# Gates stage and next layer's modulation: order of loads, size of a norm, and where four chunks are computed

### Which function is being tuned?

```python
for i in range(DEPTH):                                   # DEPTH = 2
    m_l = jnp.split((s_l @ w_mod[i] + b_mod[i])[:, None, :], 6, axis=-1)   # w_mod[i]: 1024 x 6144
    m_c = jnp.split(s_c @ w_mod[i] + b_mod[i], 6, axis=-1)
    h = modulate(rms_norm(x), m[0], m[1])                # per stream
    ...                                                  # projection, attention, mixer_rwkv7
    x = x + m[2] * rms_norm(y, g_post_mix[i])
    h = modulate(rms_norm(x, g_pre_ffn[i]), m[3], m[4])
    f = ec_moe(h, ...)                                   # router softmax, top_k per expert, SwiGLU
    x = x + m[5] * rms_norm(f, g_post_ffn[i])

def mixer_rwkv7(...):
    kk = heads(k * k_k)
    kk = kk / jnp.maximum(jnp.sqrt(jnp.sum(kk * kk, axis=-1, keepdims=True)), 1e-12)
    for d in range(2):
        w = ... w0[d] + jnp.tanh(wl) @ w_up[d] ...
        a = jax.nn.sigmoid(a0[d] + al @ a_up[d])
        kd = k * (1 + (a - 1) * k_a)
        seq = [r, decay, kd, v, -kk, kk * heads(a)]
```

### Which lines change?

In the gates stage the store of chunk k-2 goes behind the load of chunk k. The norm of kk is summed for each head and token into 24 columns, rooted and inverted there, and spread back over the channels with 24 matmuls against the identity; the first modulation matmuls and the second group of gate matmuls are queued behind that. kd's affine term `1 + (a - 1) * k_a = a * k_a + (1 - k_a)` is computed on ScalarE. Chunks 0 to 3 of layer 1 leave the readout and go into the routing of layer 0 with two weight slots of their own and one bank each for product and join.

```diff
 rwkv_gates, sync:
                 for k in range(MOD_N):
                     m.load(sync, k, layer)
+                    if k >= 2:
+                        m.store(sync, k - 2)
                     m.load_rows(sync, k, layer)
-                    if k >= 1:
-                        m.store(sync, k - 1)
-                m.store(sync, MOD_N - 1)
+                for k in range(MOD_N - 2, MOD_N):
+                    m.store(sync, k)
 scalar:
+                def blend(n, db):
+                    act.wait_ge(gated, n)
+                    act.wait_ge(rested, 1)
+                    act.activation(r.kd[:, db, :], r.b[:, db, :], ACT.Identity, bias=rest[:, db % 2:db % 2 + 1],
+                                   scale=cols[:, C_KA + db % 2:C_KA + db % 2 + 1]).then_inc(blended, 1)
 ...
-                        act.activation(tmp2[:, :, :].rearrange("p b (h n) -> p b h n", h=2), ns[:, :, :, 0:HALF],
-                                       ACT.Sqrt).then_inc(rooted, 1)
+                        act.activation(inv[:, :], sums, ACT.Sqrt).then_inc(rooted, 1)
 ...
+                    if n >= 10 and n % 2 == 0:
+                        blend(n, (n - 10) // 2)
+                blend(16, 3)
                 m.evict(act, 0)
 tensor (NORM_AT = 4, SPREAD_AT = 8, MOD_AT = (8, 12)):
-                        for blk in range(2):
-                            for half in range(2):
-                                mm = pe.matmul(ns[:, blk, half, 0:HALF], g.cst[:, O_HB:O_HB + P],
-                                               tmp[:, blk, half * HALF:(half + 1) * HALF], start=True, stop=True)
+                        for t in range(NT):
+                            for blk in range(2):
+                                c = t * B_HEADS + 2 * blk
+                                mm = pe.matmul(sums[:, c:c + 2], tmp[:, blk, t * P:(t + 1) * P], g.cst[:, O_HS:O_HS + 2],
+                                               start=True, stop=True)
                         mm.then_inc(summed, 1)
+                    if n == SPREAD_AT:
+                        pe.wait_ge(inverted, 1)
+                        for t in range(NT):
+                            for blk in range(2):
+                                for h in range(2):
+                                    c = t * B_HEADS + 2 * blk + h
+                                    mm = pe.matmul(ns[h * HD:h * HD + HD, blk, t // 3, t % 3 * P:t % 3 * P + P],
+                                                   inv[:, c:c + 1].to_broadcast([P, HD]), g.ident, start=True, stop=True)
+                        mm.then_inc(spread_out, 1)
                     if n == MOD_AT[0]:
-                        pe.wait_ge(rooted, 1)
+                        pe.wait_ge(normed, 1)
                         m.multiply(pe, 0)
 vector:
-                link(dve.tensor_scalar(tmp2[:, :, :], tmp2[:, :, :], 1e-12, None, ALU.max))
-                link(dve.reciprocal(tmp2[:, :, :], tmp2[:, :, :]))
-                link(dve.scalar_tensor_tensor(r.nkk[:, :, :], r.nkk[:, :, :], -1.0, tmp2[:, :, :], ALU.mult, ALU.mult))
+                link(dve.tensor_scalar(inv[:, :], inv[:, :], 1e-12, None, ALU.max))
+                dve.reciprocal(inv[:, :], inv[:, :]).then_inc(inverted, 1)
+                dve.wait_ge(spread_out, 1)
+                dve.scalar_tensor_tensor(nkk4, nkk4, -1.0, ns[:, :, :, 0:HALF], ALU.mult, ALU.mult).then_inc(normed, 1)
 ...
-                dve.wait_ge(gated, 16)
-                for db in range(4):
-                    blk = db % 2
-                    link(dve.tensor_scalar(r.kd[:, db, :], r.b[:, db, :], 1.0, cols[:, C_KA + blk:C_KA + blk + 1],
-                                           ALU.subtract, ALU.mult))
                 for d in range(2):
-                    link(dve.scalar_tensor_tensor(r.kd[:, 2 * d:2 * d + 2, :], r.kd[:, 2 * d:2 * d + 2, :], 1.0, kT,
-                                                  ALU.add, ALU.mult))
+                    dve.wait_ge(blended, 2 * d + 2)
+                    link(dve.tensor_tensor(r.kd[:, 2 * d:2 * d + 2, :], r.kd[:, 2 * d:2 * d + 2, :], kT, ALU.mult))
 rwkv_readout (and the same on the other engines):
-        m = Modulation(g, a, "rn", [10, 11, 0, 1, 2, 3], w,
+        m = Modulation(g, a, "rn", [10, 11], w,
 ...
-                with pe.If(layer < DEPTH - 1):
-                    for k in range(MOD_HERE, MOD_HERE + MOD_NEXT):
-                        m.multiply(pe, k)
-                        m.join(pe, k)
 routing, sync:
                 for n in range(LEAD):
                     sync.dma_start(f.w_raw[:, n, :, :], lead_part(g, layer, n)).then_inc(f.w_loaded[n], 16)
+                with sync.If(layer < DEPTH - 1):
+                    for k in range(2):
+                        m.load(sync, k, following)
+                        m.load_rows(sync, k, following)
                 for n in range(LEAD, RAW_SLOTS):
                     sync.dma_start(f.w_raw[:, n, :, :], expert_part(g, layer, 0, n - LEAD)).then_inc(f.w_loaded[n], 16)
 ...
+                with sync.If(layer < DEPTH - 1):
+                    for k in range(2, MOD_NEXT):
+                        m.load(sync, k, following)
+                    for k in range(2, MOD_NEXT):
+                        m.store(sync, k - 2)
+                        m.load_rows(sync, k, following)
+                    for k in range(MOD_NEXT - 2, MOD_NEXT):
+                        m.store(sync, k)
+                    m.wait_stored(sync, MOD_NEXT)
 tensor:
                 mm.then_inc(aff_turned, 1)
+                with pe.If(layer < DEPTH - 1):
+                    for k in range(MOD_NEXT):
+                        m.multiply(pe, k)
+                        m.join(pe, k)
                 pe.wait_ge(lists_ready, 1)
 scalar (behind the exponential) and gpsimd (behind the norm):
+                    for k in range(MOD_NEXT):
+                        m.keep(act, k)
+                        m.evict(act, k)
+                    for k in range(MOD_NEXT):
+                        m.fold(pool, k)
+                    pool.wait_ge(m.folded, MOD_NEXT)
```

More of the change, by code:

```diff
@@ L936, in rwkv_gates @@
         a = Scope(nc, stack)
-        tmp, tmp2 = a.sb("rg_tmp", [P, 2, T]), a.sb("rg_tmp2", [P, 2, T])
+        tmp = a.sb("rg_tmp", [P, 2, T])
         restart = a.sb("rg_restart", [P, T])
@@ L942, in rwkv_gates @@
         bon = z[:, 0, 0:NT * B_HEADS].rearrange("p (t h) -> p t h", h=B_HEADS)
+        sums = ns[:, 1, 1, HALF:HALF + NT * B_HEADS]
+        inv = a.sb("rg_inv", [P, NT * B_HEADS])
+        rest = a.sb("rg_rest", [P, 2])
+        rested, blended = g.sem("rg_rested"), g.sem("rg_blended")
+        inverted, spread_out, normed = g.sem("rg_inverted"), g.sem("rg_spread"), g.sem("rg_normed")
         loaded, acted, looked, gated = g.sem("rg_loaded"), g.sem("rg_acted"), g.sem("rg_looked"), g.sem("rg_gated")
@@ L946, in rwkv_gates @@
         scanned, excluded = g.sem("rg_scanned"), g.sem("rg_excluded")
-        NORM_AT = 4
+        NORM_AT, SPREAD_AT = 4, 8
         MOD_AT, MOD_N = (8, 12), 6
@@ L1035, in _ @@
                 link(dve.memset(restart[:, 0:T:CH], 0.0))
+                dve.tensor_scalar(rest[:, :], cols[:, C_KA:C_KA + 2], -1.0, 1.0, ALU.mult, ALU.add).then_inc(rested, 1)
                 dve.wait_ge(rooted, 1)
-                link(dve.tensor_scalar(tmp2[:, :, :], tmp2[:, :, :], 1e-12, None, ALU.max))
-                link(dve.reciprocal(tmp2[:, :, :], tmp2[:, :, :]))
-                link(dve.scalar_tensor_tensor(r.nkk[:, :, :], r.nkk[:, :, :], -1.0, tmp2[:, :, :], ALU.mult, ALU.mult))
+                link(dve.tensor_scalar(inv[:, :], inv[:, :], 1e-12, None, ALU.max))
+                dve.reciprocal(inv[:, :], inv[:, :]).then_inc(inverted, 1)
+                dve.wait_ge(spread_out, 1)
+                nkk4 = r.nkk[:, :, :].rearrange("p b (h n) -> p b h n", h=2)
+                dve.scalar_tensor_tensor(nkk4, nkk4, -1.0, ns[:, :, :, 0:HALF], ALU.mult, ALU.mult).then_inc(normed, 1)
+                dve.wait_ge(normed, 1)
                 dve.wait_ge(gated, 8)
@@ L1487, in rwkv_readout @@
         mps = a.ps("ro_mps", [P, MOD_W])
-        MOD_HERE, MOD_NEXT = 2, 4
-        assert DEPTH == 2
-        following = DEPTH - 1
+        MOD_HERE = 2
         w = [g.fm[:, 0:6, :].rearrange("p a b -> p (a b)")[:, 0:KD * MOD_W].rearrange("p (k n) -> p k n", k=KD),
              a.sb("ro_mod_w", [P, KD, MOD_W])[:, :, :]]
-        m = Modulation(g, a, "rn", [10, 11, 0, 1, 2, 3], w,
+        m = Modulation(g, a, "rn", [10, 11], w,
                        g.fm[:, 7:11, :].rearrange("p a b -> p (a b)")[:, 0:2 * MOD_W].rearrange("p (s n) -> p s n", s=2),
@@ L1515, in _ @@
                 sync.dma_start(g.w_out_sb[:, :, :], at(g.w_out, layer).rearrange("(k p) n -> p k n", p=P)).then_inc(g.w_out_loaded, 16)
-                with sync.If(layer < DEPTH - 1):
-                    for k in range(MOD_HERE, MOD_HERE + MOD_NEXT):
[L1518 to L1527, removed]
+                for k in range(MOD_HERE):
+                    m.store(sync, k)
```

(16 more changed lines are left out.)

### Where does the old version spend its time?

The page is one execution under the profiler, slowest core; times in us unless marked ns, Lnnn a source line. Parts: engine busy times, 40 slices in busy tenths (PEclk is TensorE's granted clock), DMA queues, the critical chain, the costliest instruction groups (busy, mean ns, idle before and its releaser), DMA issues. The chain is left out here.

```text
span 3027.1 us, 55348 instructions
## 1 busy us (share of the span) xinstructions
PE 2472.5 (82%) x23076; PEld 1918.0 (63%) x23076; DVE 1912.4 (63%) x2233; ACT 1347.9 (45%) x1540; POOL 582.3 (19%) x442
## 2 busy tenths in 40 slices
PE   2998877688665999999926997857966599999993
PEld 0997653486354777777716995626845567777772
DVE  1343666564434999899933336765643589998994
ACT  2212544232222767777723115533313267777772
POOL 2111002443231121111022010025421201111102
PEclk7998997799785999999968999978987599999996
DMA  7210003103525999999934100040032599999993
GB/s 265 73 49 25 1 1 109 65 4 115 201 87 220 359 385 379 382 382 381 367 114 154 61 8 25 1 172 3 4 133 110 227 346 383 387 379 379 387 375 122
DMA packets 132612, 576.75 MB, mean 191 GB/s; under 512 B 12528, under 2 KB 35824, under 8 KB 82944
## 3 DMA queue, kind: packets, MB, share of 16 engines
q1 hardware_dynamic: 125232, 548.50, 47.2%
q0 software_dynamic: 7168, 25.17, 3.5%
HBM read 537.88 MB, written 38.90 MB: 191 GB/s over the span
## 5 line engine op out<-in xcount | busy, mean ns | idle before, releaser
L2178 ACT ACTIVATE ff_w_hi<-ff_w_raw 128x2048 fp32r<-128x2048 f32 x376 | 720.1, 1918 | 308.2 <-PE ex_gp L2102 128.5
L2225 DVE TENSOR_TENSOR ff_w_lo<-ff_w_raw,ff_w_hi 128x2048 fp32r<-128x2048 f32 x376 | 835.5, 2285 | 14.8 <-ACT ff_w_hi L2178 14.8
L2247 POOL DMA_INDIRECT summed<-ex_ye,ex_sent x32 | 90.7, 2835 | 917.5 <-issue 683.7
L2096 PE MATMUL ex_up<-ff_w_hi,ex_xe_hi 128*96 128x512 f32 x512 | 203.8, 398 | 5.9 <-ACT ff_w_hi L2178 5.9
L2096 PE MATMUL ex_gp<-ff_w_hi,ex_xe_hi 128*96 128x512 f32 x512 | 205.3, 401 | 3.3 <-DVE ex_xe_lo L2280 3.3
L2096 PE MATMUL ex_yp<-ff_w_hi,ex_hidT_hi 128*96 128x512 f32 x512 | 203.2, 397 | 3.7 <-DVE ex_hidT_lo L2280 3.7
L2097 PE MATMUL ex_gp<-ff_w_hi,ex_xe_lo 128*96 128x512 f32 x512 | 203.1, 397 | 0.0
L2097 PE MATMUL ex_yp<-ff_w_hi,ex_hidT_lo 128*96 128x512 f32 x512 | 203.0, 397 | 0.0
L2097 PE MATMUL ex_up<-ff_w_hi,ex_xe_lo 128*96 128x512 f32 x512 | 201.6, 394 | 0.0
L620 PE MATMUL pj_ps<-pj_w_hi,pj_hT_hi 128*128 128x256 f32 (+1 forms) x576 | 163.7, 284 | 3.4 <-DVE pj_w_lo L545 3.4
L620 PE MATMUL pj_ps<-pj_w_hi,pj_hT_lo 128*128 128x256 f32 (+1 forms) x576 | 162.5, 282 | 0.0
(11 more groups left out here) (336 smaller groups left out, 5578.0 us busy)
## 6 DMA issues: line engine op xcount, KB each, us to landing
ff_w_raw<-w_e_gate SPq DMA_DIRECT2D x128, 1024.0 KB, 6.9
ff_w_raw<-w_e_up SPq DMA_DIRECT2D x128, 1024.0 KB, 10.1
ff_w_raw<-w_e_down SPq DMA_DIRECT2D x128, 1024.0 KB, 8.6
rk_pmh<-w_mod SPq DMA_DIRECT2D x12, 2048.0 KB
pj_w<-w_in SPq DMA_DIRECT2D x20, 1024.0 KB, 5.3
mod_w<-w_mod SPq DMA_DIRECT2D x4, 2048.0 KB, 16.2
fm<-w_mod SPq DMA_DIRECT2D x4, 2048.0 KB, 9.6
ro_mod_w<-w_mod SPq DMA_DIRECT2D x4, 2048.0 KB, 11.3
```

Source lines behind the costliest of these rows:

```text
L2096: pe.matmul(out[:, half, :], hi(2 * q + i), w_hi[:, i, cols], start=(q == 0 and i == 0), stop=False)
L2178: act.activation(f.w_hi[:, n % HI_SLOTS, :, :], f.w_raw[:, n % RAW_SLOTS, :, :], ACT.Copy).then_inc(s.hi, 1)
L2225: eng.tensor_tensor(f.w_lo[:, n % HI_SLOTS, :, :], f.w_raw[:, n % RAW_SLOTS, :, :], f.w_hi[:, n % HI_SLOTS, :, :].bitcast(F32), ALU.subtra ...
L2247: pool.indirect_dma_start(g.summed[:, :], bass.IndirectOffsetOnAxis(sent[:, u:u + 1], 0), ye[:, u, :], None, compute_op=ALU.add).then_inc( ...
```

### What were the times without the change?

| what | value |
|---|---|
| median of 3 runs | 3026.66 us (3024.05 to 3031.46) |
| profiled execution, its own time | 3029.01 us |
| its span in the trace | 3027.1 us |
| busy share PE / DVE / ACT / POOL | 82% / 63% / 45% / 19% |
| gates block, layer 0: first instruction to the first of the next block | 484.62 to 561.75 us |
| routing, layer 0: first clear of a DRAM tile; first instruction of the experts | 898.28; 959.45 us |
| granted TensorE clock, 938 to 958 us, as a share of full speed | 0.50 |
| DMA share and rate, 925 to 938 us; 938 to 958 us | 0.83, 318 GB/s; 0.00, 1 GB/s |

### Did it help?

The edit cost 0.56% of the run time.

The changed kernel took 3044.43 us (median of 5 runs, 3037.62 to 3047.40) against 3026.66 us for the kernel before (median of 5 runs too): the ratio is 1.0056, with a 95% interval of 1.0041 to 1.0071. It is slower, by 17.8 us of medians. The profiled execution took 3042.57 us, its span is 3040.7 us.

What follows compares the result with a forecast made beforehand. Each touched block was taken to count by its longest chain, in the gates stage the modulation chain. 17 us less, 12.5 more and 3 less made 7.5 us faster: 3019 us, between 3008 and 3029.

Steps and rivals of the forecast that it cites:

- The first two terms: Layer 0: the readout loses its tail, 17.0 us less; the routing gains four chunks, 12 to 13 us more.
- The third: Gates stages of both layers: looser loads spent on a later start, 1 to 2 us saved per layer, 3 us booked.
- The readout: Layer 0, root to the next block: 26.7 us falls to layer 1's 9.7 without chunks, removing 17.0 us.
- The routing: Layer 0 with four added chunks: fourth weight load near 960, block ends near 972, 12 to 13 us come back.
- the token lists: Routing of layer 0: claimed not to end the block; the fourth weight load and its chain would.
- The gates stages: VectorE about 12 us shorter, but the modulation chain ends the block; last load about 541, 1 to 2 us saved per layer.
- the later start: Gates stage: the first modulation multiply waits for the normalised kk and moves from 501 to about 508 us.
- that queue: Gates stage, ScalarE: the blends of kd's affine term stand ahead, so the first evict comes near 524 instead of 513.02.
- the forecast 541: Gates stage: the last weight load, waiting for GpSimd's fold of chunk 2, issued at about 541 us, before at 540.75.
- The prediction's own way to end slower: Spreading matmuls at low clock, 10 us not 5; evict 530, last load 547, 6 us per gates stage, about 3034 us; slower 0.10.

Runs made afterwards that it cites:

- second profile: The changed kernel itself, unaltered, run and profiled once more beside the kernel before: 3042.95 us against 3032.59, ratio 1.0037.
- first comparison: The changed kernel with all its edits, in the original runs against the kernel before: 3044.43 us against 3026.66, ratio 1.0056.

### Why was the prediction wrong?

The prediction was 3019 us, 7.5 us faster, from three terms: 17 us less in the readout, 12.5 us more in the routing, 3 us less in the two gates stages. The kernel took 3044.43 us and was 17.8 us slower, outside the range of 3008 to 3029. The first two terms came out, -16.3 and +12.0 us. The third did not: the two gates blocks grew by 12.7 us together, because the last weight load of each was issued 6.5 to 7.7 us later in its block. That is the main cause. The experts stage of layer 0 took 4.4 us more, and some 5 us of the miss lie in stages that the change leaves alone or are noise.

**The readout: right.** From the root of the variance to the next block it took 26.7 us before and 9.7 after.

**The routing: right, in size and in chain.** It grew by 12.0 us against 12.5 forecast. The third and the fourth chunk wait for their weights (the fourth's landed at 946.96 us, its multiply started at 947.01), and the fourth chunk's multiply, folds and store end the block, 12.5 us later; the token lists do not. So the move of four chunks gives 16.3 us and takes 12.0. Besides, the first expert of layer 0 met a stretch at half the clock. Windows of the trace, busy time of each engine, then the granted clock, the DMA share and GB/s; first the kernel before, then the kernel after:

```profile
core 0: us, PE busy (x) PEld busy (x) DVE busy (x) ACT busy (x) POOL busy (x), PEclk, DMA share, GB/s
985.00:990.00 5.00, 4.76 (x22) 3.05 (x21) 5.00 (x3) 5.00 (x4) 0.00 (x0) 1.00 0.44 141
```

```profile
core 0: us, PE busy (x) PEld busy (x) DVE busy (x) ACT busy (x) POOL busy (x), PEclk, DMA share, GB/s
985.00:990.00 5.00, 4.80 (x11) 3.16 (x12) 4.82 (x3) 5.00 (x4) 0.00 (x0) 0.50 0.28 72
```

The granted clock there is 0.50, the slower of its two levels (1.2 GHz), and was 1.00 (2.4 GHz). The experts stage of layer 0 took 585.9 us before and 587.2 to 590.5 in the seven profiles with the moved chunks. With the move alone and the gates stage as before, the kernel ran at 0.9993 of the time before (0.9977 to 1.0008), which is nothing measurable. That low stretch was not in the prediction. All seven profiles with the moved chunks have it, the one of before has not. But layer 1, which has no such chunks, shows a low stretch of 3 to 7 us in its first expert in several profiles, that of the kernel before among them, and no run took the move alone back. Whether the moved chunks bring it stays open.

**The gates stages: the step that failed.** The prediction said that the last weight load would be issued at about 541 us, as before, and yet booked 1 to 2 us saved in each layer; with the load where it was, its own reading gives no saving, and nothing stood behind these 3 us. Counted from the block's first load, the last one was issued at 62.5 us in layer 0 and not at 56, and the blocks grew by 6.4 and 6.3 us. The block ends 18 to 23 us after its last weight load in every kernel profiled, so what delays that load delays the block. Three things set it, and the runs separate them:

- The norm on 24 columns. It takes a reciprocal of 9.75 us off VectorE, which was not what held the chain, and in exchange puts spreading and a product ahead of the first modulation multiply, which had only needed the root. The multiply moved from 16.4 to 25.0 us into the block. Of these 8.6 us, 5.8 are the spreading and the product. Another 2.6 come from the clock: the gate matmuls behind the sums took 5.48 us at a granted clock of 0.50, where they had taken 2.85 at 0.98, and that goes with the narrow sums in all sixteen blocks profiled (5.48 us in eight with them, 2.84 to 2.94 in eight without). With the norm alone as before, the last load came 8.0 us earlier, the blocks shrank by 6.9 and 4.4 us, and the kernel took 3020.37 us. The prediction had the later start (508 us, that is 23.3 into the block); it was off by 1.8 us and did not have the clock.
- kd's affine term on ScalarE. With it alone back on VectorE the blocks shrank by 6.6 and 4.1 us and the kernel took 3021.89 us. The four ScalarE operations stand ahead of the first evict and delay it by 3.1 us; the prediction had that queue (evict at 524, that is 39.3 us into the block, where 41.7 was measured). What it mis-sized is the chain behind the evict: it put 17 us from there to the last load, and it took 20.8. In the change that is 0.65 us to the first fold, 9.0 for the folds of chunks 0 and 1, 7.1 for the subtractions, 2.8 for the fold of chunk 2 and 1.3 for the small transfers ahead of the load. In the kernel before, the two folds (9.7 us, beside VectorE's scans) and the subtractions (7.1) already came to 16.8, so 17 us leaves nothing for the last two items. So the last load came 6.2 us later in the block than the forecast 541: 2.4 are the later evict and 3.8 this chain. With the affine term on VectorE the chain took 17.6 us, since the folds ran beside operations with one input and took 5.9 us.
- The order of loads and stores. It works: with norm and kd as before and only the new order, the last load came at 47.9 us, the blocks took 69.2 and 69.5 us, and the kernel took 3015.69 us, 0.9945 of the time before. With the old order put into the changed kernel it took 3049.81 us. The prediction let the later start eat this gain; under the new order the two delays cost 14.2 us in layer 0, where the order had given 7.8.

The prediction's own way to end slower named the right size, 6 us a block and a last load at 547 (62.3 us into the block; 62.5 measured), but not by its route, so the match is luck. The 24 spreading matmuls took 3.94 us and not 10, and 5.38 where the granted clock was 0.51 throughout (in the kernel with kd's affine term back on VectorE). The first evict came at 41.7 us into the block and not at 45.3, and the chain behind it was longer than the 17 us assumed there too.

**The sum.** For each kernel the difference of its two gates blocks to those of before, plus the -2.3 us that the move alone measured, gives: norm as before -0.9 (measured -5.6), kd as before -0.3 (-4.1), old order +23.4 (+23.9), only the new order -14.8 (-16.9), the change +10.4 and in its second profile +13.2. The change measured +17.8 in its first comparison and +10.4 in its second. The difference is mostly in the kernel before, whose median was 3026.66 us in the first and 3032.59 in the second; the change took 3044.43 and 3042.95. The second agrees with the blocks within 3 us; the first is 7 us above them. The profiles of the first differ by 13.6 us only, and 5.0 of these are in the scan's chunks of layer 1. That stage took 171.5 us in the second profile, and over all profiles it varies from 169 to 175 us with the same code, with 174.2 in the kernel that has only the new order. What makes it long stays open. For the norm as before the sum also misses: the interval of its ratio gives -9.4 to -3.0 us, so 2 us or more of its gain lie outside the gates blocks and are not explained.

### What carries over to other kernels?

In a block that all engines leave together, find the one instruction whose time plus a nearly constant tail gives the end (here the issue of the last weight load), and price each part of a change by how much it moves that instruction. Relief for an engine that is not on this chain costs time where it puts work into other engines' queues ahead of the chain. Making a group of matmuls narrower can also leave a lower clock to the group behind it (here 5.48 us instead of 2.85), so that group is priced too. When a bundle of edits ends slower, undo them one at a time: here the looser loads and the moved chunks were 16.9 us faster than the kernel before, and the two reliefs took that back and more.

### What did the runs show of the hardware?

GpSimd slows down beside VectorE by the kind of VectorE instruction. The folds of two chunks, four operations on 2x512, took 5.9 us beside TENSOR_SCALAR, 9.0 us beside TENSOR_TENSOR and SCALAR_TENSOR_TENSOR, and 9.7 us beside scans. VectorE slows down too. Its two SCALAR_TENSOR_TENSOR of 128x1536, 3.54 us in the kernel before, took 12.60 us in the change, where GpSimd's four subtractions ran over them; the subtractions kept their 1.79 us each. Four TENSOR_SCALAR of 620 ns took 5.29 us beside the folds. In the kernel before, it was the first TENSOR_SCALAR that met the four subtractions, and it took 8.61 us instead of 0.62: a VectorE operation was held until all four were done.

Sums over partitions with the data as the stationary operand were not cheap at the low clock: the 12 products of 128x2 took 5.28 us, and before the four sums of 384 columns took 5.26 us. Shrinking the output from 384 columns to 2 brought TensorE nothing there: 12 weight loads of 128x128 took the place of 4, and they alone were busy for 5.19 of the 5.28 us.

TensorE's granted clock rose later behind them. With the four wide sums it was up (0.98, 2.4 GHz) from 498 us, 13 us into the block; with the 12 narrow ones it stayed at 0.50 (1.2 GHz) until 503, 21 us into the block, although the engine was busy without a gap in both.
